# In a hybrid decoder layer, the first gate product of the next FFN step goes ahead of this step's sixteen down products

## What was changed

The first gate product (A11) of the next step is issued by TensorE behind the up products and ahead of the down products. Its result is copied by ScalarE at the start of the next step, ahead of that step's operands 4 and 5. Its low part (`op_lo_part(i + 1, 0)`), which VectorE wrote after the fourth down product had been added, is now written behind `result_lo` of results 1 and 2 and ahead of `combine` of result 3. Its high part keeps its place. Step 3 still begins with all seven gate products, and the last step has no next product.

```diff
-            def seven_products(i, j):
+            def seven_products(i, j, part):
...
-                for m, (bh, bl), bank, opens, copies, results in meets:
+                for m, (bh, bl), bank, opens, copies, results in meets[part]:
...
                 else:
-                    for j in range(2):
-                        seven_products(i, j)
+
+                    seven_products(i, 0, slice(0 if i == PLAIN else 1, PRODUCTS))
+                    seven_products(i, 1, slice(0, PRODUCTS))
+                    if not last:
+                        seven_products(i + 1, 0, slice(0, 1))
                 for n, (h, d) in enumerate(down_order(i)):
...
             def seven_step(i):        # ScalarE
                 block, last = 2 * (i - PLAIN), i == ITERS - 1
+                if i > PLAIN:
+                    copy_result(block, 0, 0)
                 for m in (2, 3, 4, 5) if i == PLAIN else (4, 5):
                     op_hi_part(i, m)
                 for m in range(PRODUCTS):
-                    if m in (A11, S1, S2, S3):
+                    if m in (A11, S1, S2, S3) and (i == PLAIN or m != A11):
...
             def seven_step(i):        # VectorE
...
                 for m in range(PRODUCTS):
                     if m >= 3:
+                        if m == 6 and not last:
+                            op_lo_part(i + 1, 0)
                         combine(i, 1, m - 3)
                         result_multiply(i, m - 3)
...
                 for n in range(14 if last else 16):
                     added(i, n)
-                    if not last and n in (3, 5):
-                        op_lo_part(i + 1, n // 2 - 1)
+                    if not last and n == 5:
+                        op_lo_part(i + 1, 1)
```

## The computation

```python
def swiglu(h, w_gate, w_up, w_down):
    return (jax.nn.silu(h @ w_gate) * (h @ w_up)) @ w_down
...
        h = modulate(rms_norm(x, norm_ffn1[l]), sh1, sc1)
        x = x + FFN_RES_WEIGHT * g1[:, None, :] * swiglu(h, ffn1_gate[l], ffn1_up[l], ffn1_down[l])
...
        x = x + g2[:, None, :] * token_mixing(h, w_in[l], ...)
...
        x = x + FFN_RES_WEIGHT * g3[:, None, :] * swiglu(h, ffn2_gate[l], ffn2_up[l], ffn2_down[l])
    return rms_norm(x, norm_final)
```

## Baseline

| | before |
|---|---|
| measured time, median of 3 runs | 1032.5 us (1030.82 to 1033.96) |
| span of the profiled execution, slowest core | 1037.5 us |
| spans of the 8 cores in it | 1020.4 to 1037.5 us |
| PE busy | 936.8 us (90%) |
| DVE busy | 701.0 us (68%) |
| ACT busy | 404.5 us (39%) |
| POOL busy | 247.7 us (24%) |
| granted TensorE clock, slowest core | 0.946 |

### Profiler output for the unedited kernel

How to read it: one execution, slowest core, us unless ns; L and a number is a source line. 1 busy time by engine, 2 the same in 40 slices (tenths; PEclk the granted TensorE clock), 3 DMA queues, 4 the chain that set the end, 5 groups by cost and what they waited for, 6 DMA issues and landing times.

```text
span 1037.5 us, 10694 instructions; the slowest of 8 cores (1020.4 to 1037.5 us)
## 1 busy us (share of the span) xinstructions
PE 936.8 (90%) x3980; PEld 743.7 (72%) x3980; DVE 701.0 (68%) x875; ACT 404.5 (39%) x659; POOL 247.7 (24%) x147
## 2 busy tenths in 40 slices
PE   7578797889599999999999999999999985989996
PEld 3356685778478787878878787887887763668885
DVE  5988985656875847556484655748567855468876
ACT  3545432322314142241324224142345443367774
POOL 2440454589411211210121121012116100000000
PEclk8888998989899999999999999999999997988889
DMA  8753796751002012120111212021124569039980
GB/s 270 267 196 106 238 307 194 244 173 41 21 25 76 22 48 76 41 81 12 70 41 41 81 41 81 1 82 41 41 84 130 126 175 320 1 129 332 327 306 20
DMA packets 35983, 127.30 MB, mean 123 GB/s; under 512 B 4018, under 2 KB 5210, under 8 KB 35548
## 3 DMA queue, kind: packets, MB, share of 16 engines
q1 hardware_dynamic: 34484, 123.48, 35.8%
q10 hardware_dynamic: 1032, 1.57, 1.3%
q0 software_dynamic: 416, 1.57, 0.5%
HBM read 124.51 MB, written 2.10 MB: 122 GB/s over the span
## 4 chain that ended last, share of the span: by engine, by line
PE 61%; DVE 20%; DMA 10%; issue 4%; ACT 3%; POOL 2%; SPq 0%; DVEq 0%; ACTq 0%; POOLq 0%
PE ps L728 15%; PE ps L730 15%; PE ps L729 15%; PE ps L1175 7%; DMA mod_raw<-w_modT_in 4%; PE ps L1192 3%; DMA line_dram<-line 3%; DVE mod_raw L1774 2%; DVE ring_lo L1815 2%; DVE acc L1891 2%; DMA bias<-line_dram 2%; POOL acc L650 2%; PE ps L1112 1%; DVE u_lo L2019 1%; DVE x L1941 1%
## 5 line engine op out<-in xcount | busy, mean ns | idle before, releaser
L1941 DVE SCALAR_TENSOR_TENSOR x<-ps,gate_v,x 128x512 f32<-128x512 f32 x176 | 128.8, 747 | 41.6 <-PE ps L730 40.9
L656 POOL TENSOR_TENSOR mod_raw<-mod_raw,c_act 128x1024 f32<-128x1024 f32 x36 | 96.1, 2673 | 128.4 <-DMA mod_raw<-w_modT_in 128.2
L1820 DVE TENSOR_TENSOR op_lo<-w_raw,op_hi 128x512 fp32r<-128x512 f32 x80 | 60.4, 755 | 79.8 <-ACT op_hi L1288 79.8
L1288 ACT ACTIVATE op_hi<-s_sums 128x512 fp32r<-128x512 f32 x64 | 39.7, 630 | 181.6 <-PE ps L730 108.7
L728 PE MATMUL ps<-u_lo,op_hi 128*128 128x512 f32 x256 | 101.2, 395 | 8.4 <-DVE u_lo L2019 8.4
L730 PE MATMUL ps<-u_hi,op_hi 128*128 128x512 f32 x256 | 100.2, 391 | 0.0
L729 PE MATMUL ps<-u_hi,op_lo 128*128 128x512 f32 x256 | 100.1, 391 | 0.0
L728 PE MATMUL ps<-h_lo,op_hi 128*128 128x512 f32 x256 | 99.6, 389 | 0.0
L729 PE MATMUL ps<-h_hi,op_lo 128*128 128x512 f32 x256 | 99.6, 389 | 0.0
L730 PE MATMUL ps<-h_hi,op_hi 128*128 128x512 f32 x256 | 99.6, 389 | 0.0
L728 PE MATMUL ps<-h_lo,ring_hi 128*128 128x512 f32 x160 | 68.1, 426 | 21.9 <-DVE h_lo L1876 13.7
(11 more groups left out here) (259 smaller groups left out, 2052.9 us busy)
## 6 DMA issues: line engine op xcount, KB each, us to landing
w_raw<-wstream_in SPq DMA_DIRECT2D x91, 512.0 KB, 4.3
mod_raw<-w_modT_in SPq DMA_DIRECT2D x72, 512.0 KB, 7.9
raw_h<-wstream_in SPq DMA_DIRECT2D x51, 512.0 KB, 6.4
x<-xT_in SPq DMA_DIRECT2D x4, 1024.0 KB, 10.0
wo_hi<-wo_in SPq DMA_DIRECT2D x1, 3072.0 KB, 14.0
line_dram<-line ACTq DMA_DIRECT2D x1, 1536.0 KB
w_uq<-uq_in SPq DMA_DIRECT2D x1, 1024.0 KB, 7.1
wo_lo<-wo_in SPq DMA_DIRECT2D x1, 1024.0 KB, 18.7
```

The costliest lines, as they stand in the source:

```text
L656: nc.gpsimd.tensor_tensor(mod_raw[:, n % MOD_SLOTS, :], mod_raw[:, n % MOD_SLOTS, :], c_act[:], ALU.mult).then_inc(mod_products, 1)
L1288: act.activation(op_hi[:, m % RING, :], op_source(i, m), ACT.Copy).then_inc(hi_split, 1)
L1820: dve.tensor_tensor(op_lo[:, m % RING, :], op_source(i, m), op_hi[:, m % RING, :].bitcast(F32), ALU.subtract).then_inc(lo_split, 1)
L1941: dve.scalar_tensor_tensor(out=x[:, d, half(h)], in0=ps[:, 4 + n % 4, :], scalar=gate_v[:, 0, d:d + 1], in1=x[:, d, half(h)], op0=ALU.mult ...
```

## Timing with the edit

Slower: a run takes 1.3% more time than it did.

The changed kernel is slower: the ratio to the kernel before is 1.0134, with a 95% interval of 1.0097 to 1.0172. On 1032.5 us that is 13.8 us (10 to 17.8), or about 1046.3 us. L numbers are lines of each run's own kernel.

What follows compares the result with a forecast made beforehand. The prediction took TensorE to bound the kernel where the change acts, with one gap per step. Longer idling at seven boundaries, 7 x 1.2 = 8.4 us, gave 1032.5 + 8.4 = 1040.9 us, range 1036 to 1045.

Steps and rivals of the forecast that it cites:

- The gap in the old order: First down product waits at seven step boundaries, 8.4 us in all; the longer moved product should end these waits.
- The new gap: At each seven-product step boundary the moved gate product waits for op_lo behind both u_lo; TensorE idles 1.2 us longer.
- the sum 7 x 1.2 = 8.4 us: Seven boundaries between seven-product steps, each with 1.2 us more TensorE idle time, added to 1032.5 us.
- The way to the other side: Shifted GpSimd sums free VectorE's multiply and first u_lo; op_lo ends 1.5 us sooner, 0.3 us less idle per boundary, 1030.4 us.
- Lost cover for the next operands: Following gate products lose one product of cover, but their operands stand ready well ahead: nothing given back or added.

## Afterwards

### Why the prediction was right in direction and too low in size

The measured loss is 13.8 us (10 to 17.8); 8.4 us was forecast, and 1046.3 us lies outside the range of 1036 to 1045 us. The main cause of the loss is that TensorE idles 2.3 us instead of 1.1 us (means of 56 boundaries) at each of seven step boundaries, because VectorE writes the low part of the moved gate product's operand only behind two instructions, `u_lo` of results 1 and 2, of which the first is stretched to about 1.7 us beside a GpSimd sum. That costs in two ways: about 9 us of waiting, and about 6 us because TensorE's clock then drops to half behind about four of the seven boundaries. The stage of the seven-product steps, which holds the whole loss, is 14.8 us longer. With the same product moved, but that low part written ahead of the two `u_lo`, the kernel took 1.0006 of the time before.

- **The gap in the old order.** The prediction put 8.4 us of waits on the first down product of the seven steps, and saw that the moved product is longer than the gap. Both are so: after the change the down products wait for nothing. When the operand's low part was written ahead of the two `u_lo` and GpSimd's sum was held back behind it as well, no gap was left and the kernel took 0.9898 of the time before, so this gap was really there to be won.
- **The new gap.** It expected VectorE to write the operand's low part only behind the `u_lo` pair, and TensorE to start 1.2 us later relative to the up products. The trace shows an idle time of 2.24 us in place of 1.04, and 2.32 in place of 1.09 in the mean of all cores. That term is right. With the gap filled by matmuls of no use, so that the clock stayed up, the stage of the seven-product steps took 9.0 us more than before; 8.4 was forecast.
- **The step that failed** is the sum 7 x 1.2 = 8.4 us, taken as the whole loss, with every matmul behind the gap at the speed that it had before. What a longer idle time does to TensorE's clock is not a term of it: it was put at nothing, and no reason was given. In the changed kernel the granted clock falls from 1.00 to 0.50, as a rule shortly after TensorE has resumed, its matmuls start 0.43 us apart in place of 0.23, and each such stretch costs 1.6 us; there are 32 in 56 boundaries, hence 6.4 us per core. In the kernel before no boundary shows one; its gaps there are 0.65 to 1.67 us. The missing term is shown from both sides: filling the gap of the changed kernel took 5.75 us out of the stage and left no half-speed stretch, and lengthening the gap to about 2.4 us in the old order of TensorE gave 1.0136 of the time before and 35 such stretches.
- **A row that could have warned.** The trace of the kernel before has such a drop on its slowest core, just behind the last of the seven-product steps (start us, us, instruction):

```profile
785.13 0.39 PE L730 MATMUL ps<-u_hi,op_hi 128*128 128x512 f32 x1
786.82 1.05 PE L735 MATMUL ps<-consts,acc 128*128 128x1 f32 x8 [1.30 <-POOL acc L650]
787.73 0.49 PE L728 MATMUL ps<-u_lo,op_hi 128*128 128x512 f32 x1
...
790.03 0.63 PE L730 MATMUL ps<-u_hi,op_hi 128*128 128x512 f32 x1
```

Here 2.60 us pass from the start of one 512-column matmul to that of the next, with 1.30 us of idle time and eight matmuls of one column in between. At a boundary of the changed kernel where the clock fell, the same distance is 471.31 - 468.69 = 2.62 us. From 789.3 to 792.6 us the granted clock is 0.50. It happens at this place on three of the eight cores, and the prediction took no price from it.

- **The clock's lower level.** The Trainium skill, "TensorE: Matmul & The Clock Gate", Part 1, describes the lower clock as the default state, which activity releases. The trace agrees: 1.00 behind busy stretches, 0.50 behind some of the gaps over 2 us.
- **The way to the other side** was that GpSimd's sums no longer stretch VectorE's multiply and first `u_lo`, which was priced at 0.3 us less idle time per boundary and 1030.4 us. They do stretch them in the changed kernel, the `u_lo` pair still taking 2.37 us. So the condition did not come about by itself. With the sum held back behind the operand's low part the pair took 1.48 us, the gap 0.85 us, and the kernel 1.0003 (0.9983 to 1.0022) of the time before. The gap is then 0.2 us shorter than in the kernel before, not 0.3; the stage gained 1.3 us by it, and the kernel's time shows no gain.
- **Lost cover for the next operands.** It was put at nothing, and nothing of it shows: with the low part written ahead and the sum held back, the moved product and the down products behind it followed the up products without a gap at all 56 boundaries.

### What to carry to other kernels

To hide a wait behind a piece of independent work, look at when that work's own operands are ready, and put whatever makes them ahead of the work being hidden; here one 0.69 us instruction in a late place of VectorE's queue made a loss of 1.3%. With it in an early place the loss was gone, and with the GpSimd sum out of its way as well there was a gain of 1.0%. Price a longer idle time of TensorE by more than its own length: read the granted clock behind gaps of that length anywhere in the trace and on every core, outside the changed stage too, and where none that long exists, widen the range on the slow side.

### What the runs showed of the hardware that was not expected

- Gaps of 2.04 to 3.05 us on TensorE, in a stage where it is otherwise busy, brought the granted clock to 0.50 in 67 of 112 cases (the changed kernel and the old order with a longer gap). At the 224 boundaries with gaps up to 1.67 us (the kernel before, the low part written ahead, the gap filled, the sum held back) it stayed at 1.00. Length alone doesn't decide within the first group: a gap of 2.05 us was followed by the drop and one of 2.56 us wasn't. Nor is the idle time as the profile counts it the whole measure: behind 1.30 us of it and eight one-column matmuls the clock fell in the kernel before. What decides there stays open.
- The clock mostly fell when TensorE was at work again: in 63 of the 67 cases up to 1.5 us after it had resumed (the median of the 67 is 0.9 us), and in 4 in the last 0.5 us of the gap.
- A VectorE instruction with two inputs in SBUF ended about 0.55 us after the GpSimd sum that it met: in the rows shown the multiply took 1.0 to 1.2 us and the next one about 1.7 us in place of 0.69, while `combine`, which reads one input from PSUM, kept 0.69 us beside a sum. The Trainium skill, "SBUF — State Buffer", section "SBUF: two separate sides", states that such VectorE instructions and GpSimd's share a port pair that one of them locks for a whole instruction. The traces agree: whichever instruction stood in that place, `u_lo` or `op_lo`, took about 1.7 us, and with the sum held back the long durations moved to the instructions behind `op_lo`.
